# Opening of a hybrid S5 and pooling decoder layer: u before v in the first in-projections, w_out's transfers moved, skip diagonals loaded

### Which function is being tuned?

```python
h = rmsnorm(x, norm_mix_g)
proj = h @ w_in                       # 1024 -> 512 (u) + 512 (v)
u, v = proj[..., :512], proj[..., 512:]
# S5: 32 groups x 16 channels, 64 complex states per group
bu = einsum('gph,nlgp<-nlgh', b_bar, u)
h_t = a_bar * h_{t-1} + bu_t          # scan over 2048 tokens
y = real(einsum('ghp,nlgp->nlgh', c, h_t)) + d_skip * u
y = gelu(y); y = y * sigmoid(y @ w_glu)
# pooling: trailing means over 2, 4, 8, 16 tokens, minus the token
out = (grouped(pooled) @ w_pool) * pool_scale
x = x + concat([y, out]) @ w_out
# then: rmsnorm, gated FFN with a causal conv of width 3, residual, final rmsnorm
```

### What was edited?

On TensorE the first block's in-projection computes the four u tiles first, all eight k, and then the four v tiles; the second block's is cut likewise, with `within_chunks(0)` between u and v. ScalarE's order is changed to suit, and its casts into B8 are mixed with copies of the second block's transposed x; the GELU of block 0 stands ahead of the copies of block 1's v. VectorE does the first block's pooling after its first scan, not before. The sync queue sends u out ahead of four loads of x. The skip diagonals H8 are no longer computed by VectorE but stored as float32 in an input and loaded with a cast by GpSimd's queue, after u of block 0 is out. The first half of w_out is issued ahead of two statistics steps on GpSimd, and the second half after y of block 0 has been read back.

```diff
@@ sync queue
-        for n in range(4, 12):
+        for n in range(4, 8):
             x1_load(n)
         u_out(0)
         u_in(0)
+        for n in range(8, 12):
+            x1_load(n)
@@ within_chunks, TensorE
-                e.wait_ge(s_h8, 2)
+                e.wait_ge(s_h8, 16)
@@ TensorE
         for k in range(8):
             e.wait_ge(s_wic, k + 1)
-            for m in range(8):
-                o = bank(m) if m < 4 else rb(("i", 0, m))
-                ins = e.matmul(o, lhsT=w_in[:, k, m * 128:(m + 1) * 128], rhs=hT[:, k, :], start=(k == 0), stop=(k == 7))
+            for m in range(4):
+                ins = e.matmul(bank(m), lhsT=w_in[:, k, m * 128:(m + 1) * 128], rhs=hT[:, k, :], start=(k == 0), stop=(k == 7))
                 if k == 7:
                     ins.then_inc(s_i)
+        for m in range(4, 8):
+            for k in range(8):
+                ins = e.matmul(rb(("i", 0, m)), lhsT=w_in[:, k, m * 128:(m + 1) * 128], rhs=hT[:, k, :], start=(k == 0), stop=(k == 7))
+            ins.then_inc(s_i)
...
         for c in range(4):
+            if c == 2:
+                norm1_tr(1, 0)
+                norm1_tr(1, 1)
...
-        norm1_tr(1, 0)
-        norm1_tr(1, 1)
         chunk_states(0)
         norm1_tr(1, 2)
         norm1_tr(1, 3)
-        in_proj(1, range(8))
+        in_proj(1, range(4))
         within_chunks(0)
+        in_proj(1, range(4, 8))
+        from_states(0)
         norm1_tr(2, 0)
         norm1_tr(2, 1)
-        from_states(0)
@@ ScalarE
+        evac_in(0, range(4))
         for n in range(4, 8):
             square1(n)
...
-        evac_in(0, range(8))
         normed1(4)
-        for c in range(4):
-            if c == 2:
-                normed1(5)
+        normed1(5)
+
+        def evac_b8(c):
             e.wait_ge(s_gtr, c + 1)
             e.activation(out=B8[:, 4 * c:4 * c + 4, :, :, :].rearrange("p q r a n -> p (q r) a n"),
                          in_=bank(2 * (c % 2), 2).rearrange("p (a x n) -> p x a n", a=2, n=64), func=AF.Copy).then_inc(s_bst)
+
+        evac_in(0, range(4, 8))
+        evac_b8(0)
+        evac_b8(1)
+        evac_tr1(1, 0)
+        evac_tr1(1, 1)
+        evac_b8(2)
+        evac_b8(3)
+        normed1(6)
+        normed1(7)
...
-        evac_tr1(1, 0)
-        normed1(6)
-        evac_tr1(1, 1)
-        normed1(7)
         evac_tr1(1, 2)
         evac_tr1(1, 3)
         for n in range(8, 12):
             square1(n)
-        e.wait_ge(s_t8, 16 * T8)
-        e.activation(out=T8m[:, 0::2], in_=T8s[:, :, 0::2, :].rearrange("p j g h -> p g j h"), func=AF.Copy).then_inc(s_t8a)
         evac_in(1, range(4))
         normed1(8)
         normed1(9)
+        e.wait_ge(s_t8, 16 * T8)
+        e.activation(out=T8m[:, 0::2], in_=T8s[:, :, 0::2, :].rearrange("p j g h -> p g j h"), func=AF.Copy).then_inc(s_t8a)
+        gelu_y(0)
         evac_in(1, range(4, 8))
...
-        gelu_y(0)
         evac_tr1(2, 2)
@@ VectorE
-        def skip_diagonals(c0, n):
-            TT(out=H8[:].rearrange("p x k m -> p (x k) m")[:, c0:c0 + n], in0=identb[:].unsqueeze(1).broadcast_to([128, n, 128]),
-               in1=V(V_D8 + c0, n).unsqueeze(2).broadcast_to([128, n, 128]), op=ALU.mult).then_inc(o.up(s_h8))
-
-        e.wait_ge(s_idb, 16)
-        skip_diagonals(0, 8)
...
-        skip_diagonals(8, 24)
...
-        e.wait_ge(s_zero, 5)
-        pool_sums(0)
-
         e.wait_ge(s_kmm, 1)
...
-        e.wait_ge(s_v, o.n[s_v])
-        pool_less(0)
...
             if b == 0:
+                e.wait_ge(s_zero, 5)
+                pool_sums(0)
+                pool_less(0)
                 pool_sums(1)
                 pool_less(1)
@@ GpSimd
+        e.wait_ge(s_um, 128)
+        e.dma_start(out=H8[:], in_=h8_d).then_inc(s_h8, 16)
         e.dma_start(out=pool_w[:], in_=k3(pool_w_d)).then_inc(s_poolw, 16)
         e.dma_start(out=w_glu[:], in_=k3(w_glu_d)).then_inc(s_wglu, 16)
...
+        e.wait_ge(s_kmm, 1)
+        e.dma_start(out=w_out[:, 0:4, :], in_=k3(w_out_d)[:, 0:4, :]).then_inc(s_wout, 16)
         for n in range(8, 12, 2):
             inv1(n, 2)
-        e.wait_ge(s_kmm, 1)
-        e.dma_start(out=w_out[:, 0:4, :], in_=k3(w_out_d)[:, 0:4, :]).then_inc(s_wout, 16)
...
         halo(1)
+        inv1(SAMP1)
         e.wait_ge(s_t8m, 1)
         e.wait_ge(s_t8a, 1)
+        e.wait_ge(s_ygu, 16)
         e.dma_start(out=w_out[:, 4:8, :], in_=k3(w_out_d)[:, 4:8, :]).then_inc(s_wout, 16)
-        inv1(SAMP1)
```

More of the change, by code:

```diff
@@ L32 @@
 TL = NS + 4
-V_G1, V_PS, V_DS, V_CW, V_CB, V_IC, V_IO, V_HP, V_IE, V_D8, V_G2 = 0, 8, 12, 16, 148, 192, 256, 320, 321, 338, 370
-NV = 378
+V_G1, V_PS, V_DS, V_CW, V_CB, V_IC, V_IO, V_HP, V_IE, V_G2 = 0, 8, 12, 16, 148, 192, 256, 320, 321, 338
+NV = 346
 SP_ARE, SP_AIM, SP_LDT, SP_BRE, SP_BIM, SP_CRE, SP_CIM = 0, 16, 32, 48, 304, 560, 816
@@ L69, in build_program @@
     s5p_d = din("s5p", [128, NSP])
+    h8_d = din("h8", [128, 8, 4, 128])
     h0_d = din("h0", [128, 2, NQ, NS])
@@ L314, in build_program @@
     turns_in(0, range(4, 8))
+    turns_tr1(1, (0, 1))
     turn(("k",), s_kd, 1, 2)
-    turns_tr1(1, range(4))
+    turns_tr1(1, (2, 3))
     turns_in(1, range(8))
@@ L1694, in _pack_inputs @@
     vecs[:, V_G2:V_G2 + 8] = A(inp["norm_ffn_g"])[0].reshape(8, 128).T
-    vecs[:, V_D8:V_D8 + 32] = np.tile(skip.transpose(2, 1, 0).reshape(16, 32), (8, 1))
+    h8 = np.zeros((8, 16, 8, 4, 8, 16), f32)
+    for j in range(8):
+        for h in range(16):
+            h8[j, h, :, :, j, h] = skip[:, :, h].T
     dk = np.zeros((32, 4, 4, 2, 16), f32)
@@ L1716, in _pack_inputs @@
         "vecs": vecs, "g3b": row(inp["norm_final_g"]),
-        "dk": dk.reshape(32, 512), "ident": np.eye(128, dtype=f32), "s5p": s5p,
+        "dk": dk.reshape(32, 512), "ident": np.eye(128, dtype=f32), "s5p": s5p, "h8": h8.reshape(128, 8, 4, 128),
     }
```

### What did one profiled run look like?

One profiled execution on the slowest core, in us unless ns is written; L12 is line 12 of the kernel. 1 busy time (PEld: TensorE's weight loads), 2 busy tenths in 40 slices (PEclk: granted clock), 3 DMA queues, 4 the chain that ended last, 5 costly groups with the idle time before them and its releaser, 6 DMA issues.

```text
span 741.2 us, 12299 instructions; the slowest of 8 cores (729.2 to 741.2 us)
## 1 busy us (share of the span) xinstructions
PE 658.4 (89%) x4464; PEld 319.9 (43%) x4464; DVE 475.4 (64%) x459; ACT 404.3 (55%) x613; POOL 184.8 (25%) x181
## 2 busy tenths in 40 slices
PE   0666758989788898999999999999999999999995
PEld 0334525445444344444444444444444444444442
DVE  6998849679883664587777677777777642243222
ACT  5987475664839645776776766667664211111111
POOL 2542310100311121534434343232332210000000
PEclk9997969999999899999999999999999999999999
DMA  8956745392795330764454342221200633234311
GB/s 238 337 98 188 134 130 183 114 256 64 188 254 181 128 143 30 163 146 118 100 122 121 85 114 76 68 86 58 86 0 1 203 117 114 89 114 146 112 59 57
DMA packets 38410, 92.99 MB, mean 125 GB/s; under 512 B 5456, under 2 KB 15552, under 8 KB 38320
## 3 DMA queue, kind: packets, MB, share of 16 engines
q1 hardware_dynamic: 32064, 80.52, 34.6%
q0 software_dynamic: 6288, 11.70, 9.1%
HBM read 78.60 MB, written 22.96 MB: 137 GB/s over the span
## 4 chain that ended last, share of the span: by engine, by line
PE 80%; DMA 9%; ACT 3%; issue 3%; SPq 3%; DVE 1%; POOL 0%; ACTq 0%; DVEq 0%; POOLq 0%
PE ps L821 42%; PE ps L867 21%; PE ps L666 5%; PE ps L593 5%; DMA um<-sb_uJ 3%; DMA sb_x<-x 2%; PE ps L683 2%; PE ps L654 2%; DMA sb_stg<-w_in 2%; SPq L405 1%; DMA x<-sb_x 1%; ACT sb_h L987 1%; ACT sb_hT L899 1%; PE ps L572 1%; PE ps L608 1%
## 5 line engine op out<-in xcount | busy, mean ns | idle before, releaser
L821 PE MATMUL ps<-sb_h,sb_w_up 128*128 128x512 bf16 x1408 | 315.8, 379 | 3.4 <-ACT sb_h L987 3.4
L1372 DVE SCALAR_TENSOR_TENSOR sb_cvt<-ps,sb_vecs,sb_cvt 128x1023 f32<-128x1023 f32 (+1 forms) x88 | 112.8, 1282 | 93.4 <-ACT sb_cvt L1153 93.4
L821 PEld LDWEIGHTS ps<-sb_h,sb_w_up 128*128 128x128 bf16 x1408 | 112.7, 97 | 129.4 <-issue 5.2
L1153 ACT ACTIVATE sb_cvt<-ps,sb_vecs 128x1024 f32<-128x1024 f32 (+1 forms) x88 | 105.5, 1201 | 100.1 <-PE ps L823 57.1
L1655 POOL TENSOR_TENSOR sb_actT<-sb_cvt 128x1024 bf16<-128x1024 f32 (+1 forms) x44 | 103.6, 2355 | 204.1 <-DVE sb_cvt L1374 194.8
L867 PE MATMUL ps<-sb_w_dn,sb_actT 128*128 128x512 bf16 x704 | 152.3, 379 | 0.0
L1374 DVE SCALAR_TENSOR_TENSOR sb_cvt<-ps,sb_vecs,sb_cvt 128x1022 f32<-128x1022 f32 x88 | 112.8, 1282 | 9.2
L867 PEld LDWEIGHTS ps<-sb_w_dn,sb_actT 128*128 128x128 bf16 x704 | 68.8, 98 | 83.1 <-issue 0.4
L1568 POOL TENSOR_SCALAR sb_stae<-sb_stat 128x1 f32<-128x1 f32 (+2 forms) x43 | 16.3, 379 | 307.3 <-ACT sb_yo L1195 136.0
L1195 ACT ACTIVATE sb_yo<-sb_xd 128x1024 f32<-128x1024 f32 (+1 forms) x17 | 18.0, 1057 | 122.9 <-DVE sb_xd L1554 122.9
L976 ACT ACTIVATE sb_w_up<-sb_wsd,sb_vecs 128x256 bf16<-128x256 f32 x152 | 64.2, 498 | 0.0
(11 more groups left out here) (227 smaller groups left out, 599.9 us busy)
## 6 DMA issues: line engine op xcount, KB each, us to landing
sb_wsd<-w_up SPq DMA_DIRECT2D x38, 512.0 KB, 3.8
sb_x<-x SPq DMA_DIRECT2D x22, 512.0 KB, 7.9
x<-sb_x SPq DMA_DIRECT2D x16, 512.0 KB, 4.9
sb_xd<-x SPq DMA_DIRECT2D x16, 512.0 KB, 4.0
y<-sb_yo SPq DMA_DIRECT2D x16, 512.0 KB, 2.9
sb_w_dn<-w_down POOLq DMA_DIRECT2D x22, 256.0 KB, 4.4
sb_stg<-w_in SPq DMA_DIRECT2D x8, 512.0 KB, 13.9
sb_x1b<-x SPq DMA_DIRECT2D x6, 512.0 KB, 8.6
```

The lines of the kernel that those rows point to most:

```text
L821: ins = e.matmul(o[:, i * 512:(i + 1) * 512], lhsT=w, rhs=h2[2 * u + i][:, k, 0:512], start=(k == 0), stop=(k == 7))
L1153: e.activation(out=cvt[:, n % 2, gv, 0:1024 - c0], in_=bank(2 * pair(h), 2)[:, c0:1024], func=AF.Identity, scale=cw(ch, 2), bias=cb(ch)).t ...
L1372: STT(out=c1, in0=p1, scalar=cw(ch, 1), in1=c1, op0=ALU.mult, op1=ALU.add).then_inc(o.up(s_v))
```

### What were the times without the change?

| | |
|---|---|
| median of 3 runs | 739.34 us (737.84 to 740.01) |
| profiled execution: time, span of its slowest core | 742.19 us, 741.2 us |
| TensorE matmul busy | 658.4 us (89% of the span) |
| VectorE, ScalarE, GpSimd busy | 475.4, 404.3, 184.8 us |
| 46.5 to 62.1 us: TensorE busy, granted clock | 4.47 us, 0.68 |
| 81.4 to 101.2 us: TensorE busy, granted clock | 7.23 us, 0.71 |
| 150 to 250 us: TensorE busy, granted clock | 84.54 us, 0.95 |

### What was expected?

It took two DRAM round trips of u, holding up TensorE near the start, as the bound. Gains of 2 to 4 us by the next block's chunk states, kept by later blocks, gave 736.5 us, range 731.5 to 740.5.

### What happened to the run time?

The kernel now needs 0.95% more time.

The changed kernel takes 745.92 us (745.09 to 747.81) against 739.25 us (737.84 to 740.01) for the kernel before: a ratio of 1.0095, with a 95% interval of 1.0071 to 1.0118. It is 6.7 us slower.

A forecast was written before the change was run, and what follows sets the result against it.

The forecast's parts named there:

- The u half ends about 6 us sooner: First block's in-projection: with u first, its u half ends about 6 us sooner, a little less than half of 16.43 us.
- The chunk states of block 0 follow the casts into B8, near 59 us, a gain of 3 us: Wait for block 0's chunk states, ending at 62.14 us before: near 59 behind four later ScalarE casts, gaining 3 us.
- With w_out's second half moved, the second write of u comes down from 14.38 us to about 5.35: u's second DRAM round trip: its write falls back towards 5.35 us, some 9 us less, not all of it gain.
- Block 1's chunk states come 2 to 4 us sooner: Next block's chunk states: 2 to 4 us sooner, despite GELU waiting for from_states and v's copies behind GELU and pooling.
- The diagonals' load should land in time: Skip diagonals' added 1 MB transfer: 13.1 us, like half of w_out, landing in time; VectorE work saved off the chain.
- The way to lose, w_out's second half or the diagonals landing late: Late w_out half holds up the first output projection, or late diagonals the within-chunk products; either could give 743 us.

### Why was the prediction wrong?

The prediction was 736.5 us, and the time was 745.92, where the kernel before took 739.25. Its reading of the first 60 us held; what failed was two steps after that. In the times below, "block 1's chunk states" are the products that start block 1's state update, and T8m is the matrix of the within-chunk products, which is written to DRAM (as KB) and read back in eight pieces.

- **The u half ends about 6 us sooner.** Right: the copies of u started at 39.43 us instead of 44.97. (It called 6 us a little less than half of the 16.43 us that the whole in-projection took; it is 37% of it.)
- **The chunk states of block 0 follow the casts into B8, near 59 us, a gain of 3 us.** Right: the casts ended at 58.21 and the chunk states started at 58.35, after 62.14 before.
- **With w_out's second half moved, the second write of u comes down from 14.38 us to about 5.35.** Right in size: it landed 4.3 us after its last issue. (The 13.1 us that it gave each of w_out's halves is the median of 11.5 and 14.6.) But on the slowest core the write no longer ended any wait. It was out by 89.51 us, and GELU started at 97.79, for want of from_states, the products of C8 and the states that complete y.
- **Block 1's chunk states come 2 to 4 us sooner.** This is the step that failed. They came 8.8 us later (107.8 us against 99.0, median of the cores). The prediction saw that GELU would wait for from_states behind block 1's v half, and that the v copies would come behind GELU and the later pooling, but set no price on either. From GELU's start to the last transposed tile copied, 3.9 us became 10.3, since the v copies, two normalisations and two more tiles moved there, while ScalarE sat idle for 12.65 us ahead of GELU, waiting for from_states. With the order of block 1 put back on TensorE, ScalarE and VectorE, all transfers left as changed, the kernel took 735.52 us (one time). That is the larger part of the loss, about 10 us.
- **The diagonals' load should land in time.** It did, some 18 us ahead of its use (issued at 51.73, 14.4 us to land, used at 84.10). The prediction asked only whether the transfer itself would be late, not whom it would hold up. With w_out's first half, now issued at 56.69 us instead of 76.84, it filled the DMA engines while T8m made its round trip: the KB write took 8.0 us instead of 2.9 and a piece of the way back 7.9 instead of 3.0 (median), and TensorE waited 13.5 us for T8m ahead of the within-chunk products, with the v half behind them. With the diagonals computed again and w_out's first half issued after u of block 1 was out, the kernel took 739.5 us; this part is 5 to 6 us.
- **The way to lose, w_out's second half or the diagonals landing late.** Neither happened: both landed before they were wanted, w_out's second half 13.8 us after its issue at 112.54, with the first output projection starting at 138.44. What the transfers held up was T8m's trip, which the diff does not touch, and the larger loss came by the order of operations.

So the main cause is the new order of block 1, which put GELU behind the v half and 6.4 us more of ScalarE's work behind GELU; the second cause is T8m, delayed by the transfers that the change put beside it. With block 1's order put back, the diagonals computed again and w_out's first half issued after u of block 1 was out, the rest of the change kept, u first in it, the kernel took 730.6 us, a ratio of 0.989 (0.9858 to 0.9922) to the kernel before. The gain that the prediction saw was there, about 8.5 us, larger than it said, and the other parts of the same change spent it and 6.7 us more. How those 8.5 us divide between the early u and w_out's move away from the second write of u was not tried; both of its halves there go out later than in the kernel before. Of the order's cost, the v half alone was moved back ahead of the within-chunk products, which gave 740.3 us; how the rest divides between GELU's place, the transposes and the pooling was not tried either. The pooling has a part in it: the v copies wait for a copy on GpSimd behind it, and with the transfers out of the way but the new order kept, that copy ended at 88.89 us, after GELU's start at 88.27, so ScalarE's order alone could not have put the v copies into the wait ahead of GELU.

### What carries over to other kernels?

When an engine's fixed order is changed, add up what stands behind the operation that waits longest, as well as when that operation can start: work that was done during a wait is free, and the same work behind the wait is paid in full. When a transfer is moved into an idle-looking stretch, list the small round trips that run there and ask what they would wait for; a transfer can arrive in good time and still be the delay. Undo such parts one at a time and together, since a bundle that loses may hold a part that wins.

### What did the runs show of the hardware?

A small transfer on the sync queue was slowed almost threefold by traffic on GpSimd's queue: 128 KB took 8.0 us to land instead of 2.9, while the casting transfers held 90.9% of the DMA engines; with the diagonals' load and w_out's first half both out of the way it took 2.8. In those 8.0 us the casting queue moved only 1.04 MB, 130 GB/s, and yet the engines were full. The Trainium skill, page "DMA: Bandwidth & Descriptors", section "Issuing engines are not separate DMA queues", says that transfers of different issuing engines run on the same 16 DMA engines and interleave; the 16.0% that the sync queue got here beside the 90.9% agrees.

After the 13.4 us in which TensorE did nothing, it restarted at the lower of its two clocks. The view by stretches after, columns: time, then busy time and count of TensorE, weight loads, VectorE, ScalarE and GpSimd, granted clock, DMA share, GB/s:

```profile
70.60:84.00 13.40, 0.00 (x0) 0.00 (x0) 12.88 (x12) 4.58 (x4) 4.50 (x2) 0.59 1.04 244
84.10:87.40 3.30, 3.30 (x63) 3.30 (x64) 3.09 (x5) 0.00 (x0) 0.00 (x0) 0.50 0.66 224
87.70:95.80 8.10, 8.10 (x35) 3.28 (x35) 1.66 (x5) 0.00 (x0) 0.24 (x1) 0.85 0.27 77
```

The kernel before, over the same within-chunk products:

```profile
81.10:83.00 1.90, 1.90 (x66) 1.88 (x65) 1.80 (x3) 0.88 (x2) 0.17 (x1) 1.00 1.04 171
```

At a granted clock of 0.50, that is 1.2 GHz, the within-chunk products took 3.3 us instead of 1.9, and the v half behind them 8.1 us at 0.85, where the u half before the wait, with as many products, took 7.06 us at 1.00. A wait on TensorE here cost its own length and some 2.4 us more.
